# From three PSUM banks for a queue of small products to two, with a second bank for the attention output

## What was changed

Bank 7 goes from the queue of halves to the attention output. Halves use banks 0 and 1 in turn, so half idx now waits until idx-2 was taken. The output of step n goes to bank 2 or 7 in turn, so `values(n)` waits until the output of step n-2 was taken, no longer that of n-1. In `BESIDE`, `sw` moves ahead of `z` in four lists, and in the second list of A the two products of `q` no longer stand between `kc` and `sw`. Two banks at the very end of the program change places.

```diff
 BESIDE = {
-    ("A", 1): [("kc",)] + ahead(2)[:1] + [("sw", "k"), ("cms",), ("vc",)] + ahead(2)[1:] + [("vb",)],
+    ("A", 1): [("kc",), ("sw", "k"), ("cms",), ("vc",)] + ahead(2) + [("vb",)],
...
-    ("B", 3): [("q", "C", 0), ("z", "C", 0), ("sw", 0), ("g", 1, 6), ("g", 1, 7)],
-    ("C", 0): [("q", "C", 1), ("z", "C", 1), ("sw", 1), ("br", 1, 0), ("br", 1, 1), ("g", 2, 0), ("g", 2, 1)],
+    ("B", 3): [("q", "C", 0), ("sw", 0), ("z", "C", 0), ("g", 1, 6), ("g", 1, 7)],
+    ("C", 0): [("q", "C", 1), ("sw", 1), ("z", "C", 1), ("br", 1, 0), ("br", 1, 1), ("g", 2, 0), ("g", 2, 1)],
...
-END_BANK = {(0, 0): 2, (1, 0): 5, (2, 0): 6, (3, 0): 4, (0, 1): 7, (1, 1): 0, (2, 1): 1, (3, 1): 2}
+END_BANK = {(0, 0): 2, (1, 0): 5, (2, 0): 6, (3, 0): 7, (0, 1): 4, (1, 1): 0, (2, 1): 1, (3, 1): 2}
...
-        OM, SB, PB, TM = 2, 3, 5, 7
-        FB = [0, 1, TM]
+        OM, SB, PB, TM = (2, 7), 3, 5, 7
...
         def taken(i):
-            return f_taken[i % 3], i // 3 + 1
+            return f_taken[i % 2], i // 2 + 1
...
-                o = ps[:, FB[idx % 3], :]
-                if idx >= 3:
-                    pe.wait_ge(*taken(idx - 3))
+                o = ps[:, idx % 2, :]
+                if idx >= 2:
+                    pe.wait_ge(*taken(idx - 2))
...
-                if n:
-                    pe.wait_ge(*at("y_taken", n - 1))
+                if n > 1:
+                    pe.wait_ge(*at("y_taken", n - 2))
...
-                        mm = pe.matmul(ps[64 * h:64 * h + 64, OM, 0:nq], lh, rh, start=j == 0, stop=j == last)
+                        mm = pe.matmul(ps[64 * h:64 * h + 64, OM[n % 2], 0:nq], lh, rh, start=j == 0, stop=j == last)
```

More of the change, by code:

```diff
@@ L491, in build @@
         step("ln_ready", 8)
-        f_made = [sem(f"f_made{i}") for i in range(3)]
-        f_taken = [sem(f"f_taken{i}") for i in range(3)]
+        f_made = [sem(f"f_made{i}") for i in range(2)]
+        f_taken = [sem(f"f_taken{i}") for i in range(2)]
         c2_loaded = sem("c2_loaded")
@@ L538, in made @@
         def made(i):
-            return f_made[i % 3], i // 3 + 1
+            return f_made[i % 2], i // 2 + 1
         def taken(i):
-            return f_taken[i % 3], i // 3 + 1
+            return f_taken[i % 2], i // 2 + 1
         def unit_at(L, *unit):
@@ L1487, in half @@
                     mm = dense(merged2, q_cols(L, hf))
-                mm.then_inc(f_made[idx % 3], 1)
+                mm.then_inc(f_made[idx % 2], 1)
                 retire(L, u, idx)
@@ L1528, in logits @@
                         idx = POINTS[n, "s"][h]
-                        pe.wait_ge(*taken(idx - 3))
-                        pe.matmul(ps[0:nq, FB[idx % 3], 0:META], q, k[:, 0:META], start=True, stop=True).then_inc(f_made[idx % 3], 1)
+                        pe.wait_ge(*taken(idx - 2))
+                        pe.matmul(ps[0:nq, idx % 2, 0:META], q, k[:, 0:META], start=True, stop=True).then_inc(f_made[idx % 2], 1)
             def turn_probs(n):
@@ L1547, in turn_probs @@
                     idx, = POINTS[n, "t"]
-                    pe.wait_ge(*taken(idx - 3))
+                    pe.wait_ge(*taken(idx - 2))
                     for h in range(2):
-                        mm = pe.transpose(ps[0:META, FB[idx % 3], P * h:P * h + nq], pw[0:nq, n % 2, h, 0:META], i2[0:nq, 0:nq])
-                    mm.then_inc(f_made[idx % 3], 1)
+                        mm = pe.transpose(ps[0:META, idx % 2, P * h:P * h + nq], pw[0:nq, n % 2, h, 0:META], i2[0:nq, 0:nq])
+                    mm.then_inc(f_made[idx % 2], 1)
             def values(n):
@@ L1603, in turn_rows @@
             def turn_rows(t, i):
-                if i and END_BANK[t, i] in FB:
-                    pe.wait_ge(*taken(max(k for k in range(len(HALVES)) if FB[k % 3] == END_BANK[t, i])))
+                if i and END_BANK[t, i] < 2:
+                    pe.wait_ge(*taken(len(HALVES) - 2 + (len(HALVES) + END_BANK[t, i]) % 2))
                 if (t, i) == (3, 1):
@@ L1661, in half @@
                 kind = u[0]
-                b = idx % 3
+                b = idx % 2
                 n = queries(L)[1] // 2 if kind in ("q", "z", "g", "br", "out") or (kind == "uq" and hf < 4) else HALF
-                o = ps[:, FB[b], 0:n]
+                o = ps[:, b, 0:n]
                 def open_():
@@ L1684, in half @@
                     if hf == 0:
-                        copy(dst[:, 1:5, :].rearrange("p a b -> p (a b)"), ps[:, FB[b], :])
+                        copy(dst[:, 1:5, :].rearrange("p a b -> p (a b)"), ps[:, b, :])
                     else:
-                        copy(dst[0:META, 0, :], ps[0:META, FB[b], 0:P])
+                        copy(dst[0:META, 0, :], ps[0:META, b, 0:P])
                 elif kind == "z":
@@ L1713, in half @@
                     n = KT[hf][1]
-                    copy(vb[0:n, hf, :], ps[0:n, FB[b], :])
+                    copy(vb[0:n, hf, :], ps[0:n, b, :])
                 elif kind == "uq":
@@ L1770, in take_probs @@
                     act.wait_ge(*made(idx))
-                    act.activation(ptm[0:META, :, 0:nq], ps[0:META, FB[idx % 3], 0:2 * P].rearrange("p (h n) -> p h n", h=2), ACT.Copy)\
-                       .then_inc(f_taken[idx % 3], 1)
+                    act.activation(ptm[0:META, :, 0:nq], ps[0:META, idx % 2, 0:2 * P].rearrange("p (h n) -> p h n", h=2), ACT.Copy)\
+                       .then_inc(f_taken[idx % 2], 1)
             for L in range(LAYERS):
@@ L1962, in rowmax @@
                         dve.wait_ge(*made(idx))
-                        om = ps[0:nq, FB[idx % 3], 0:META]
+                        om = ps[0:nq, idx % 2, 0:META]
                         if br == "A":
@@ L1967, in rowmax @@
                             m = ts(x[h][:, 0:META], om, sc, None, ALU.mult)
-                        m.then_inc(f_taken[idx % 3], 1)
+                        m.then_inc(f_taken[idx % 2], 1)
                 dve.drain()
@@ L2011, in gated @@
                 slot = (p + 4 * "ABC".index(br)) % 8
-                stt(y2[:, slot, q0:q0 + nq], ps[:, OM, 0:nq], 0.5, zs[:, pair_no(L, br, p) % 2, q0:q0 + nq],
+                stt(y2[:, slot, q0:q0 + nq], ps[:, OM[n % 2], 0:nq], 0.5, zs[:, pair_no(L, br, p) % 2, q0:q0 + nq],
                     ALU.mult, ALU.mult).then_inc(STEPS["y_taken"][0], 1)
```

## The computation

```python
def hybrid_layer(x, pos, norm_g, w_in, b_f, g_cq, g_ckv, w_uq, w_ukv, sinks, w_branch, w_out):
    h = rmsnorm(x, norm_g)
    proj = h @ w_in
    (a_q, a_k, a_v, a_f, a_z, b_cq, b_ckv, b_kr, b_z,
     c_q, c_k, c_v, c_z, gates) = jnp.split(proj, np.cumsum(SPLIT_SIZES)[:-1], axis=-1)
    log_f = jax.nn.log_sigmoid((a_f + b_f).astype(jnp.float32))
    log_cum = jnp.cumsum(log_f, axis=1)
    y_a = causal_block_attention(a_q, a_k, a_v, FOX_DH ** -0.5, log_cum)
    ...
    cq, ckv = rmsnorm(b_cq, g_cq), rmsnorm(b_ckv, g_ckv)
    ...
    y_b = causal_block_attention(q_b, k_b, v_b, (MLA_NOPE + MLA_ROPE) ** -0.5)
    qc, kc = rope(c_q, pos), rope(c_k, pos)
    y_c = sliding_window_sink_attention(qc, kc, vc, sinks)
    branches = jnp.stack([y_a * jax.nn.silu(a_z), y_b * jax.nn.silu(b_z), y_c * jax.nn.silu(c_z)], axis=2)
    proj_br = jnp.einsum('blnw,nwd->blnd', branches, w_branch)
    merged = jnp.sum(jax.nn.sigmoid(gates) * proj_br, axis=2)
    return x + merged @ w_out
```

## Where the time went without the edit

| what | value |
|---|---|
| median of 3 runs | 4514.23 us (4509.09 to 4516.65) |
| the profiled execution: its own time, its span | 4514.23 us, 4512.4 us |
| PE busy (matmuls on TensorE) | 4306.8 us, 95% of the span |
| DVE busy (VectorE) | 1458.7 us, 32% |
| ACT busy (ScalarE) | 871.3 us, 19% |
| POOL busy (GpSimd) | 330.3 us, 7% |
| chain that ended last | PE 91%, DVE 4%, ACT 2% |

### Profiler output for the unedited kernel

How to read it: one execution, slowest core, us unless ns; L and a number is a source line. 1 busy time by engine, 2 the same in 40 slices (tenths; PEclk the granted TensorE clock), 3 DMA queues, 4 the chain that set the end, 5 groups by cost and what they waited for, 6 DMA issues and landing times.

```text
span 4512.4 us, 60537 instructions
## 1 busy us (share of the span) xinstructions
PE 4306.8 (95%) x25032; PEld 2814.4 (62%) x25032; DVE 1458.7 (32%) x3554; ACT 871.3 (19%) x2219; POOL 330.3 (7%) x274
## 2 busy tenths in 40 slices
PE   7899999999999799999998999999999999999999
PEld 3676774433444377667443444477887788788878
DVE  3665661111000456665102000043223432323342
ACT  3223221001000312232001000033232212233220
POOL 0122210000000011230000000000010000002000
PEclk8999999999999999999999999999999999999999
DMA  3011002221222100110221222111111111111111
GB/s 111 25 34 42 26 19 75 84 70 65 71 78 75 56 30 25 41 38 32 85 84 53 74 75 75 69 52 53 56 57 56 57 63 60 57 57 61 57 57 66
DMA packets 71342, 261.59 MB, mean 58 GB/s; under 512 B 7920, under 2 KB 7920, under 8 KB 70816
## 3 DMA queue, kind: packets, MB, share of 16 engines
q1 hardware_dynamic: 69168, 250.62, 15.9%
q10 hardware_dynamic: 1904, 7.11, 0.5%
HBM read 253.51 MB, written 4.19 MB: 57 GB/s over the span
## 4 chain that ended last, share of the span: by engine, by line
PE 91%; DVE 4%; ACT 2%; DVEq 1%; issue 1%; DMA 0%; ACTq 0%; SPq 0%
PE ps L2233 27%; PE ps L1420 25%; PE ps L2353 10%; PE ps L2319 4%; PE ps L1439 2%; PE ps L1523 2%; PE ps L1583 2%; PE ps L2263 2%; PE ps L824 2%; PE ps L831 2%; PE ps L790 1%; PE ps L2244 1%; PE ps L816 1%; PE ps L2254 1%; PE ps L1542 1%; DVEq L1230 1%
## 5 line engine op out<-in xcount | busy, mean ns | idle before, releaser
L2233 PE MATMUL ps<-xT,ring 128*128 128x512 f32 x2656 | 1172.1, 600 | 58.0 <-ACTq L672 47.1
L2233 PEld LDWEIGHTS ps<-xT,ring 128*128 128x128 f32 x2656 | 506.9, 193 | 707.7 <-issue 707.7
L1420 PE MATMUL ps<-xT,ring 128*128 128x264 f32 (+2 forms) x3392 | 782.7, 386 | 0.0
L1420 PEld LDWEIGHTS ps<-xT,ring 128*128 128x128 f32 (+1 forms) x3392 | 632.9, 190 | 111.1 <-issue 10.8
L2353 PE MATMUL ps<-arena,ring 128*128 128x512 f32 x1024 | 440.4, 592 | 2.4 <-issue 1.0
L2353 PEld LDWEIGHTS ps<-arena,ring 128*128 128x128 f32 x1024 | 194.2, 190 | 248.6 <-issue 248.6
L1420 PE MATMUL ps<-arena,ring 128*128 128x264 f32 (+1 forms) x1408 | 321.1, 386 | 5.9 <-DVE arena L1900 3.6
L1420 PEld LDWEIGHTS ps<-arena,ring 128*128 128x128 f32 x1408 | 265.8, 191 | 51.0 <-DVE arena L1900 5.1
L1670 ACT ACTIVATE arena<-ps 128x264 f32<-128x264 f32 (+8 forms) x316 | 122.5, 388 | 618.5 <-PE ps L1420 543.7
L1053 ACT ACTIVATE arena<-ps 128x128 f32<-128x128 f32 (+1 forms) x268 | 103.3, 405 | 400.0 <-PE ps L2233 159.4
L2589 DVE TENSOR_TENSOR arena<-arena 128x512 f32<-128x512 f32 x64 | 44.3, 692 | 419.8 <-ACT arena L2468 419.8
(11 more groups left out here) (323 smaller groups left out, 4939.7 us busy)
## 6 DMA issues: line engine op xcount, KB each, us to landing
ring<-in_weights SPq DMA_DIRECT2D x467, 512.0 KB, 3.4
arena<-skew_dram ACTq DMA_DIRECT2D x8, 448.0 KB, 3.1
arena<-in_x SPq DMA_DIRECT2D x1, 2048.0 KB, 10.8
out_rows<-arena SPq DMA_DIRECT2D x8, 256.0 KB, 2.8
skew_dram<-arena ACTq DMA_DIRECT2D x4, 511.5 KB, 5.8
consts<-in_const SPq DMA_DIRECT2D x1, 1384.0 KB, 5.9
consts<-in_const ACTq DMA_DIRECT2D x1, 1252.0 KB, 5.3
arena<-in_buckets SPq DMA_DIRECT2D x1, 127.9 KB, 10.8
```

What stands on the lines that cost most here:

```text
L1420: mm = pe.matmul(o[0:m, 0:cols.stop - cols.start], ws[:, k, 0:m], src[:, k, cols], start=k == 0, stop=k == nk - 1)
L2233: m = pe.matmul(o, w[:, k, :], src[:, k, 0:S], start=k == 0, stop=k == KD - 1)
```

## Measured

Slower: a run takes 0.7% more time than it did.

The changed kernel takes 4544.48 us (median of 4 runs, 4543.06 to 4550.83) against 4514.82 us for the kernel before (4 runs): 1.007 times as long, interval 1.0057 to 1.0083. The profiled execution took 4539.18 us, its span is 4537.4 us.

A forecast was written before the change was run, and what follows sets the result against it. The prediction took TensorE to set the time in the second stack and summed new waits of 4.4 + 6 + 4 + 2 = 16 us to forecast 4530 us, 0.35% slower, with a range of 4512 to 4548 us.

The forecast's parts named there:

- TensorE sets the time in the second stack, so a new wait is added whole: Second stack: PE busy for 98.5% of the last 1812 us, so added waiting reaches the end almost whole.
- The second output bank removes nothing: Product with the values: waits only for ScalarE's copies of turned probabilities, 3.4 us, not for the previous step's gated output.
- Swaps: Swap pairs, six of eight right behind logits: VectorE, busy with maxima, adds 8 us, less 3.6 us already waited.
- The estimate of 1.3 us a pair: Half after a swap pair: with two banks it waits for VectorE to take the first swap, some 1.3 us on average.
- Up-projected queries and keys: Last two uq halves after turned probabilities end before ScalarE finishes its exponentials: 6 us over eight groups.
- The even 0.7 us in each of eight groups: Two last uq halves of each group, waiting for ScalarE behind its exponentials: estimated 0.7 us per group, 6 us in all.
- Forget terms: Short forget-term products, about 0.45 us each in fours: 4 us of added waiting in all.
- Sums of squares: Sums of squares, which already wait 3.5 us for VectorE: 2 us more.
- Long halves of 3.6 us hide every taker: Long halves in the queue: each lasts 3.6 us, enough to cover any taker, so no waiting was added for them.
- The strongest way to the other side: Earlier swaps and freed output bank remove most of 10.5 us of listed waits: about 4504 us; chance of faster 0.10.

## Afterwards

### Why the prediction was right in its direction and short in its sum

The forecast was 4530 us, 15 us slower, by a sum of 16 us over four places; measured were 29.7 us. The time, 4544.5 us, still lies in the forecast range of 4512 to 4548 us, near its upper end: the range was wide enough for a term that was missing and one that was less than half of what it measured.

The main cause: with two banks instead of three for the queue of small products, TensorE stands still wherever two short products fill both banks while VectorE or ScalarE, which take in program order, are busy with softmax work. The kernel before with its queue cut to two banks, and nothing else changed, took 4551.5 us against 4515.4 us; the new order alone, with three banks, 4510.7 us; and the changed kernel with its second output bank taken back 4546.9 us against 4544.5 us with it, with ranges that overlap. So the whole loss is the bank, the order is a small gain, and the output bank is worth nothing that these times can tell. Below, what each place cost is the time from the start of a product to that of the next, the trace of one kernel against that of the other.

- **TensorE sets the time in the second stack, so a new wait is added whole: right.** Product by product the stack became 27.9 us longer in the trace, and the median rose by 29.7 us (4514.8 to 4544.5). The share of 98.5% that it was argued from was misread: 98.50 is the mean busy time in us of 18 windows, the last of them 112 us long and the others 100. PE was busy for 97.8% of the last 1812 us, which carries the argument as well.
- **The second output bank removes nothing: right.** The product with the values waited for ScalarE's copies of the probabilities only, 4.9 and 0.8 us in the second stack, with one output bank and with two.
- **Swaps (the swapped query halves, one short matmul each), 8 us of new waits less 3.6 us of old ones, 4.4 us net: right in kind, less than half the size.** Six of the eight pairs waited behind logits, as forecast, but what follows the swaps came 11.6 us later and not 8; the old waits that went were 3.9 us, and 2.1 us came at the turning of probabilities nearby, of which the new order alone, with three banks, shows 1.7. With the other products from the last pair of B to the end of C that makes 10.4 us net. The estimate of 1.3 us a pair was taken from one pair in B, which cost 1.5 us, one step earlier; the four behind logits in C cost 2.1 us each. In one such place both swap products were done at 3491.61, VectorE began to take them at 3493.07, and TensorE stood 1.95 us.
- **Up-projected queries and keys, 6 us: right,** 5.0 us measured. The even 0.7 us in each of eight groups was right only on average: the groups cost from nothing to 1.25 us. In one case ScalarE's exponentials and probability copies ran from 4074.98 to 4076.73 while the last two of these halves ended, and TensorE stood 1.08 us:

```profile
4074.43 1.95 PE L1419 MATMUL ps<-yT,ring 128*128 128x264 f32 x8
4074.98 0.27 ACT L1763 ACTIVATE arena<-ps 16x128 f32<-16x128 f32 x1
...
4076.55 0.18 ACT L1752 ACTIVATION_READ_ACCUMULATOR arena<-arena 128x1 f32 x1
4076.64 1.57 ACT L1669 ACTIVATE arena<-ps 64x264 f32<-64x264 f32 x4
...
4077.46 1.78 PE L1419 MATMUL ps<-xT,ring 128*128 128x256 f32 x7 [1.08 <-ACT arena L1669]
```

- **Forget terms, 4 us: right,** 5.0 us measured, mostly 0.2 us for each second one, and 1.2 us at the one that came right behind exponentials.
- **Sums of squares, 2 us more: wrong in sign.** They and their neighbours came out 1.8 us shorter. The prediction counted the lost bank there (2.3 us, as the two banks alone cost) but not the new order, which starts this chain earlier (-3.6 us with three banks).
- **The extra logits of A: missing from the sum, 7.0 us.** "Long halves of 3.6 us hide every taker" was the failed step. A long product hides the taker of what was made before it, but it cannot begin until its own bank is free. In the last step of each pair in A and B, 16 logits a head that don't fit beside 512 others go through the queue, and VectorE takes them only after the 512. In B this costs nothing new, since the logits of the two heads run one after the other there; in A they run side by side and TensorE is through 1 us sooner, so it waits 0.9 us in each of eight steps. With VectorE taking them first (and the swaps spread apart), 3.8 of the 7.0 us came back at these steps.
- **The rest of the 27.9 us:** 1.7 us at the end of the program (nothing there with one output bank, 3.3 us with three banks and the new order) and 0.6 us in small pieces elsewhere; their cause stays open.

The strongest way to the other side, that earlier swaps and a free output bank would let listed waits vanish, happened in part: with three banks the new order alone took 3.6 us of waits behind the swaps away and 2 us at the sums of squares. It was too small against what two banks cost at the swaps, the extra logits, the up-projected queries and keys and the forget terms. A half of z between the two swap halves, and the extra logits taken first, brought the changed kernel to 4529.5 us, so half of its loss sat in these two; that it went where they were edited is shown by the trace, 11.7 us at the swaps and the products around them and 3.8 us at the extra logits.

### What to carry to other kernels

Before a PSUM bank is taken from a rotating queue, look for the shortest products in it and ask where their taker is in its own program at that moment: in these traces the wait is about the taker's remaining work less the work that the other banks still hold (1.95 us in C, where VectorE was done with the first swap half some 1.9 us after both were made), and it is largest just behind logits (for the engine of the maxima) and just behind turned probabilities (for the engine of the exponentials). Before a buffer is doubled, look whether any row of the waits names it; here none did. If a bank must go, spread pairs of short products with a long one between them and let the taker empty the small bank first: that halved this loss.

### What the runs showed of the hardware

- Products with 64 rows of contraction ran side by side, those with 96 rows did not. The logits of both heads, 512 columns each, took 1.14 us together in A; in B, where both heads lie on partitions 0 to 95, one head alone takes that, and the second follows. Two stretches of the kernel before's timeline:

```profile
3042.67 1.14 PE L1523 MATMUL ps<-arena 64*128 64x512 f32 x4
...
4226.26 1.12 PE L1523 MATMUL ps<-arena 96*128 96x512 f32 x2
...
4227.37 1.10 PE L1523 MATMUL ps<-arena 96*128 96x512 f32 x2
```

  The Trainium skill, "TensorE: Matmul & The Clock Gate", section "Part 3: Packing small matmuls — row/col tiling", says that products on different row groups of the array overlap; the two heads of A lie on partitions 0 to 63 and 64 to 127, and the trace agrees, 1.14 us against 2.2 us.

- Behind a wait the clock can be lower for one half. In the changed kernel a half of z took 5.35 us where it takes 3.66 us elsewhere. Windows of PE there (busy us, then the granted clock):

```profile
3534.40:3540.40 6.00, 4.16 (x22) 1.00 0.00 0
3540.40:3545.90 5.50, 5.38 (x17) 0.69 0.29 97
3545.90:3552.00 6.10, 6.10 (x37) 1.00 0.01 3
```

  The first window holds a wait of about 2 us behind swaps at a granted clock of 1.00 (2.4 GHz); in the next one the mean is 0.69, a mix of that level and 1.2 GHz, and (1 - 0.69) x 5.5 = 1.7 us were lost. The kernel before lost as much in a half of q at the start of the last layer (0.67 from 3781 to 3786.2 us, with 2.1 us of idle in the 7 us before), so the two cancel in the 27.9 us. All six traces together have nine such halves, at means of 0.57 to 0.72, each with 1.9 to 2.7 us of idle in the 6 us before it. Other waits of 2 us in the same trace, such as that behind the swaps of the pair before, brought none; with one output bank it was that pair's half of z which took 5.33 us, at 0.68, and this one took 3.66 us. So the place is not set by the wait alone, and what decides it was not tried.
